# Sample states of the state-space layers: decay on GpSimd in groups of four, addition on VectorE in groups of four

**Profiler page.** The page is one execution under the profiler, slowest core; times in us unless marked ns, Lnnn a source line. Parts: engine busy times, 40 slices in busy tenths (PEclk is TensorE's granted clock), DMA queues, the critical chain, the costliest instruction groups (busy, mean ns, idle before and its releaser), DMA issues. The chain is left out here.

```text
span 2132.8 us, 37286 instructions
## 1 busy us (share of the span) xinstructions
PE 1937.0 (91%) x14726; PEld 1823.4 (85%) x14726; DVE 1176.8 (55%) x1998; ACT 959.9 (45%) x1566; POOL 457.4 (21%) x440
## 2 busy tenths in 40 slices
PE   6899979999997569999895786999998999799999
PEld 4899969999996459999893556999988999699999
DVE  5677764555453246554444555555465777545544
ACT  3666663443342134443342444444346666534432
POOL 3222212333100004341100111334111222023420
PEclk9999989999997699999997998999998999899999
DMA  6267755555551275655636761665572677556554
GB/s 187 93 207 231 230 176 162 161 164 149 164 174 51 85 206 166 169 156 153 186 109 226 241 198 53 175 169 155 153 211 79 206 222 224 157 148 171 166 148 132
DMA packets 506127, 352.61 MB, mean 165 GB/s; under 512 B 14154, under 2 KB 487100, under 8 KB 505180
## 3 DMA queue, kind: packets, MB, share of 16 engines
q1 hardware_dynamic: 504372, 322.81, 51.7%
q0 software_dynamic: 1152, 27.13, 3.2%
q10 hardware_dynamic: 430, 0.29, 0.1%
HBM read 326.58 MB, written 50.63 MB: 177 GB/s over the span
## 5 line engine op out<-in xcount | busy, mean ns | idle before, releaser
L267 PE MATMUL ps<-xh,whi 128*128 128x288 f32 x2368 | 654.5, 302 | 9.7 <-PEq L176 9.5
L267 PE MATMUL ps<-xl,whi 128*128 128x288 f32 x2368 | 643.8, 298 | 0.0
L239 DVE TENSOR_TENSOR wlo<-raw,whi 128x2048 fp32r<-128x2048 f32 (+3 forms) x241 | 501.8, 2083 | 247.2 <-ACT whi L228 247.1
L228 ACT ACTIVATE whi<-raw 128x2048 fp32r<-128x2048 f32 (+3 forms) x241 | 419.2, 1740 | 267.4 <-PE ps L275 230.0
L267 PEld LDWEIGHTS ps<-xh,whi 128*128 128x128 f32 x2368 | 451.9, 191 | 12.0 <-issue 10.2
L267 PEld LDWEIGHTS ps<-xl,whi 128*128 128x128 f32 x2368 | 452.6, 191 | 0.8
L275 PE MATMUL ps<-xh,wlo 128*128 128x288 f32 x2368 | 353.1, 300 | 0.0
L275 PEld LDWEIGHTS ps<-xh,wlo 128*128 128x128 f32 x2368 | 327.1, 189 | 1.1
L519 POOL TENSOR_TENSOR gh<-sg,ut 128x288 f32<-128x288 f32 x88 | 216.3, 2458 | 353.0 <-ACT sg L460 353.0
L267 PE MATMUL ps<-hh,whi 128*128 128x288 f32 x704 | 189.7, 296 | 0.0
L267 PE MATMUL ps<-hl,whi 128*128 128x288 f32 x704 | 189.6, 297 | 0.0
(11 more groups left out here) (317 smaller groups left out, 2668.9 us busy)
## 6 DMA issues: line engine op xcount, KB each, us to landing
raw<-in_ffn_w_in SPq DMA_DIRECT2D x176, 512.0 KB, 5.0
raw<-in_ssm_w_in SPq DMA_DIRECT2D x80, 512.0 KB, 4.8
raw<-in_ffn_w_out SPq DMA_DIRECT2D x64, 384.0 KB, 4.1
raw<-in_ffn_w_out SPq DMA_DIRECT2D x64, 320.0 KB, 3.3
H<-in_state_ssm SPq DMA_DIRECT2D x32, 512.0 KB, 7.7
out_ssm_sample<-H SPq DMA_DIRECT2D x32, 512.0 KB, 6.5
raw<-in_ssm_w_out SPq DMA_DIRECT2D x32, 512.0 KB, 5.2
Kp<-in_cache_diff_k SPq DMA_DIRECT2D x64, 256.0 KB, 4.1
```

The costliest lines, as they stand in the source:

```text
L228: act.activation(wts["hi"][:, s, 0:width], raw[:, s, 0:width], ACT.Copy).then_inc(hi_ready.sem, 1)
L239: dve.tensor_tensor(wts["lo"][:, s, 0:width], raw[:, s, 0:width], wts["hi"][:, s, 0:width].bitcast(F32), ALU.subtract).then_inc(lo_ready.s ...
L267: pe.matmul(out, W[0][:, kk, j, :], x_[:, k, :], stop=False, start=(part == 0 and kk == 0 and x_ is seg.hi), skip_group_check=True)
```

**Timings so far.**

| | before |
|---|---|
| median of 3 runs | 2140.79 us |
| the profiled execution's own time | 2134.89 us |
| its span | 2132.8 us |
| TensorE busy | 1937.0 us, 91% |
| TensorE weight loads busy | 1823.4 us, 85% |
| VectorE busy | 1176.8 us, 55% |
| ScalarE busy | 959.9 us, 45% |
| GpSimd busy | 457.4 us, 21% |
| mean granted TensorE clock | 0.954 |

**Task.**

```python
def ssd_scan(x, dt, a, b, c, h0):
    ...
    a_cum = jnp.cumsum(adt, axis=-1)
    ...
    decay_states = jnp.exp(a_cum[..., -1:] - a_cum)
    states = jnp.einsum('bcjgn,bcgrj,bcjgrp->bcgrpn', b, decay_states, xdt)
    states = jnp.concatenate([h0.reshape(bt, 1, G, R, P, N), states], axis=1)
    chunk_a = jnp.pad(jnp.transpose(a_cum[..., -1], (0, 2, 3, 1)), ((0, 0), (0, 0), (0, 0), (1, 0)))
    new_states = jnp.einsum('bgrzc,bcgrpn->bzgrpn', jnp.exp(segsum(chunk_a)), states)
```

**Patch.** GpSimd multiplies the states of four samples by their decays in one instruction of 128 x 512, with the decays read as a stride-4 column broadcast over 128 columns. It does so once the states of that half are turned and the decays of the pair are there, in step k for pair k. VectorE then adds four outer products in one 128 x 512 instruction in step k+1, and waits for GpSimd where it waited for the decays and the turned states. A new signal (`decayed`, under the existing name `probs_scaled`) carries this.

```diff
-            padded = S("rows_padded")
+            padded, decayed = S("rows_padded"), S("probs_scaled")
...
+                def decay_h(c, half):
+                    pool.wait_ge(ea_ready.sem, ea_ready.at(c + 1))
+                    pool.wait_ge(h_turned.sem, h_turned.at(2 * c + half + 1))
+                    mine = H[:, c % 4, 4 * half:4 * half + 4, :]
+                    last_ = EA[:, c % 2, P + T - 1:P + NS:T][:, 4 * half:4 * half + 4]
+                    pool.tensor_tensor(mine, mine, last_.unsqueeze(2).to_broadcast([P, 4, P]), ALU.mult).then_inc(
+                        decayed.sem, decayed.inc())
...
                     weigh(2 * k)
+                    decay_h(k, 0)
                     weigh(2 * k + 1)
+                    decay_h(k, 1)
                     if k % 4 == 0:
                         mask_b(k // 4)
...
                 def update(c, half):
                     dve.wait_ge(outer.sem, outer.at(2 * c + half + 1))
-                    if half == 0:
-                        dve.wait_ge(ea_ready.sem, ea_ready.at(c + 1))
-                        dve.wait_ge(h_turned.sem, h_turned.at(2 * c + 2))
-                    for q in range(4):
-                        b = 4 * half + q
-                        at = P + b * T + T - 1
-                        dve.scalar_tensor_tensor(
-                            out=H[:, c % 4, b, :], in0=H[:, c % 4, b, :], scalar=EA[:, c % 2, at:at + 1],
-                            in1=ps[:, 4, q * P:(q + 1) * P], op0=ALU.mult, op1=ALU.add).then_inc(
-                            updated.sem, updated.inc())
+                    dve.wait_ge(decayed.sem, decayed.at(2 * c + half + 1))
+                    mine = H[:, c % 4, 4 * half:4 * half + 4, :]
+                    dve.tensor_tensor(mine, mine, ps[:, 4, :].rearrange("p (b n) -> p b n", b=4), ALU.add).then_inc(
+                        updated.sem, 4)
+                    updated.seen += 4
```

**Outcome.** The kernel now needs 1.4% more time.

The changed kernel takes 2174.16 us (median of 4 runs, 2169.16 to 2176.19), the kernel before on the same chips 2139.76 us. The ratio is 1.0143, 95% interval 1.0117 to 1.0169: 34.4 us slower, where 2138 us was forecast and 2145 us was the upper end of the range.

A forecast was written before the change was run, and what follows sets the result against it. TensorE was taken to bound the state-space stage; about 0.5 us inside the loop plus 0.9 us at the end of each layer gave 2 x 1.4 = 2.8 us saved, hence 2138 us, range 2130 to 2145.

The forecast's parts named there:

- TensorE bounds the stage: State-space stage, 200 to 250 us: TensorE is busy for 49.0 of 50 us at full granted clock.
- the addition of 128x512 takes about 0.68 us: VectorE's update: same size and operands as the convolution's scaling, so a half saves about 0.44 us, 64 halves 28 us.
- 2.8 us: Whole saving on the path, two layers of 1.4 us: some 0.5 us inside the loop, about 0.9 us at the end.
- At a layer's end the two updates: Nothing hides the two updates and TensorE waits between them, so both savings count: about 0.9 us in each layer.
- A decay takes about 1.5 us: GpSimd's new multiplication, sized by its weighting of 288 columns in 0.84 us; two in each chunk of about 13 us.
- The decays are done before VectorE asks for them: Decays come between turning the states and the next chunk's addition, so they should be done before VectorE asks.
- The failed step: GpSimd in the state-space stage: it idles most of a chunk, so 64 added multiplications should finish before VectorE needs them.
- The argument that the weighting keeps 0.84 us beside a busy VectorE: Same stage: GpSimd's weighting keeps 0.84 us beside busy VectorE, so slow GpSimd multiplication got little weight.
- The way to a slower kernel that the forecast did price: Decays of 4.4 us delay mask and copies; 1.5 us in 16 to 32 chunks: about 2165 us; slower by over 0.5%: 0.06.

**Why the prediction was wrong.**

The main cause: GpSimd's decays run beside VectorE's convolution taps in the odd steps, and the two block each other. The six taps of a pair grew from 3.73 us to 5.50 us in twelve steps of the kernel, and TensorE, which bounds the stage, waits at the end of the chain. With the odd steps' decays held back until the taps are done, the kernel took 2138.92 us instead of 2174.16 us; with all decays at their places but cut to a quarter of their columns it took 2139.02 us. With the decays of the even steps moved instead, which meet no taps, it stayed at 2172.4 us.

Point by point:

- TensorE bounds the stage, and the addition of 128x512 takes about 0.68 us: right. The addition took 0.685 us, and VectorE's half of the change without any decays ran 0.43% faster than before (2132.5 us, ratio 0.9957, interval 0.9942 to 0.9973). That is about 9 us where the forecast gave 2.8 us. At a layer's end the two updates went from 1.12 to 0.69 us each, as forecast; the traces show no single place for the rest, and it stays open.
- A decay takes about 1.5 us: the size was off, to the safe side. It takes 1.05 us (the median; up to 1.34 us beside the taps).
- The decays are done before VectorE asks for them: right. In the changed kernel each of the 64 additions starts at least 4 us after its decay has ended.
- The failed step: GpSimd idles most of a step and its decays end in time, so the forecast put their cost on the path at nothing. It counted GpSimd's time and the hand-over, and asked only whether VectorE slows GpSimd. It did not ask what GpSimd's work does to VectorE: the decays lengthened six taps by 1.77 us, and TensorE's wait behind them grew by 16.7 us over both layers. The argument that the weighting keeps 0.84 us beside a busy VectorE looked at one side of a two-sided contention. The kernel before already showed the other side: its taps had a mean of 691 ns and a median of 536 ns, and some took up to 1089 ns.
- The way to a slower kernel that the forecast did price was a GpSimd multiplication as slow as in the feed-forward part (2.46 us for 288 columns, so 4.4 us for a decay), whose late mask and copies reach TensorE: about 2165 us. The measured time is near it, but that is luck: decays were short, and with mask and copies back in their old places the kernel stayed at 2172.4 us.

The 2.46 us were no rate of GpSimd, but the same contention seen from its side. In the feed-forward part of the kernel before (start us, duration us) the trace reads

```profile
385.48 2.29 DVE L239 TENSOR_TENSOR wlo<-raw,whi 128x2048 fp32r<-128x2048 f32 x1 [0.94 <-ACT whi L228]
385.85 2.58 POOL L519 TENSOR_TENSOR gh<-sg,ut 128x288 f32<-128x288 f32 x1 [3.02 <-ACT sg L460]
```

VectorE's weight split, with two inputs in SBUF, takes its usual 2.29 us. GpSimd's multiplication begins inside it and ends 0.66 us after it; all 88 of them begin inside such a split. So rows with 2.46 us for one multiplication and 0.84 us for another of the same size were a sign of blocking, and the question that follows is who will stand beside the new instructions.

How an instruction of VectorE fares depends on its operands. In the changed kernel's trace (duration ns: min/median/max, then first and last start), the taps, whose two tensor inputs both lie in SBUF, and the addition, with one of them in PSUM (TensorE's accumulation memory), are

```profile
L1494 DVE SCALAR_TENSOR_TENSOR ec<-ec,vec x144: 531/538/1331, 49.6 to 1853.9; 128x312 f32<-128x312 f32 x144
```

```profile
L1619 DVE TENSOR_TENSOR H<-H,ps x64: 672/687/690, 107.5 to 1887.0; 128x512 f32<-128x512 f32 x64
```

Of the 144 taps, 56 ran beside no computing instruction of GpSimd, and none of these took over 0.55 us; the others took up to 1.33 us. Of the 64 additions, 16 ran beside a decay or a weighting, and none took over 0.69 us. By the Trainium skill, page "SBUF — State Buffer", section "Who interferes with whom", a VectorE instruction with two SBUF inputs contends with a GpSimd instruction that reads SBUF, and one with at most one SBUF input (outside the 2-port modes) does not; it calls the pair of ports that the two engines share an exclusive lock. The trace agrees: 1331 against 538 ns for the taps, 690 against 687 ns for the addition, and the feed-forward multiplication that ends only after the split. So the change moved work to GpSimd from a VectorE instruction that GpSimd could not disturb, and let it disturb one that was on the path.

From the longer taps to the longer kernel there are two steps. First the chain: VectorE's taps, ScalarE's SiLU, then in ScalarE's order the copy of the turned states, then TensorE's next product. The taps shown took 1.77 us more and began 0.4 us earlier behind the faster update, and TensorE's wait at the end grew by the difference, from 0.20 us to 1.58 us. In both layers TensorE waited 19.1 us for that copy instead of 2.4 us, 16.7 us more.

Second the clock, whose two levels are 2.4 and 1.2 GHz. From the first to the last product of this kind in each state-space layer (start and end, length, busy times and instructions of TensorE's matmuls, its weight loads, VectorE, ScalarE and GpSimd, then granted clock, DMA share, GB/s) the kernel before had

```profile
99.70:296.20 196.50, 187.30 (x1501) 176.36 (x1500) 148.02 (x322) 134.13 (x298) 50.95 (x80) 0.99 0.66 211
1642.00:1839.70 197.70, 189.31 (x1500) 178.16 (x1499) 147.91 (x322) 133.94 (x297) 39.09 (x63) 0.98 0.63 200
```

and the changed one

```profile
99.50:319.40 219.90, 200.11 (x1500) 189.10 (x1499) 146.22 (x233) 134.22 (x298) 86.76 (x109) 0.92 0.62 187
1672.40:1882.60 210.20, 192.95 (x1500) 182.30 (x1499) 145.84 (x233) 133.96 (x297) 76.57 (x93) 0.96 0.61 188
```

The same work took 23.4 and 12.5 us longer, 35.9 us together. With TensorE as the bound, the lower clock cost about 220 x 0.08 + 210 x 0.04 us, less 197 x 0.01 + 198 x 0.02 us before: an estimate of 20 us, beside the 16.7 us of waits. By the Trainium skill, page "TensorE: Matmul & The Clock Gate", section "What's actually happening", the clock is set by how busy TensorE has been recently. The rows here agree only in part. From 100 to 300 us the clock was 0.93 with 9.5 us of such waits in the layer, and 0.97 with none of them when the odd decays wait for the taps; but it was also 0.97 with 10.1 us of waits when only the even decays moved. No run changed the clock by itself, so that the 20 us come from the waits is inferred and not shown.

Two parts of the difference are not the taps'. In the first layer's first step the mask and the copies of convolution ends came late, and the step took 19.0 us instead of 13.1 us; it did so too in the kernel with the odd decays held back, whose time shows no loss. And the two profiled executions differ by 40.9 us (2173.7 against 2132.8 us), more than the 34.4 us of the medians: the 5 us outside these stretches lie in parts that the diff does not touch, and stay open.

**What to carry to other kernels.**

- Before moving elementwise work to an idle GpSimd, list what VectorE does at that moment, and which of it has two inputs in SBUF: here those instructions and GpSimd's stopped each other, whatever the busy shares said. VectorE's addition, with one input in PSUM, was safe company; put GpSimd's work beside such instructions, with a wait if need be. Here one wait was worth 35 us.
- A spread between mean and median (691 against 536 ns for the taps of the kernel before) is worth a look at the other engine: there, all taps of over 0.55 us ran beside GpSimd's weighting.
- Time taken from an engine off the path is worth little, but time given to one instruction in a chain that ends at the bounding engine costs its full excess over the slack, here 1.4 us in each of twelve steps.

**What the runs showed of the hardware that was not expected.**

- GpSimd's multiplication of 128x512, with one operand broadcast over 128 columns, takes 1.05 us, and the decay cut to 128x128 takes 0.41 us (the median; 0.475 us on average from 100 to 300 us), so 1.7 ns for each column more. By that line 288 columns would take 0.68 us (an estimate); the weighting of 128x288 with two full operands takes 0.80 us. What makes the difference is not shown.
- The blocking goes both ways, by the order of start: a weight split of 2.27 us took 3.73 us when GpSimd's mask of 1.89 us began just ahead of it, GpSimd's copy behind that mask took 2.29 us instead of 0.23 us, and in the kernel with both groups of decays moved one decay beside such a split took 3.41 us instead of 1.05 us.
